# Interleaving the last row pairs of a down projection, and moving the code projection, in an eight-core decoder trunk

## What was changed

In FFN 1 of every tile and FFN 2 of the last tile, row pair 2 takes the group order of row pair 3 (`FIRST_CHUNK_EARLY`), and the groups of the two pairs are issued as: pair 2's first five, pair 3's first five, pair 2's last two, pair 3's last two. `ones` of the first chunk moves from behind pair 3's group 5 to behind pair 2's group 5; the squares of pairs 2 and 3 are taken chunk by chunk and summed chunk by chunk (`chunk_summed`). A bank changes for pair 2. In the mixer the code projection and its evictions go ahead of k's second chunk. The issue of the weight loads is not edited; it still goes through `last_of`, which reads the plan.

```diff
--- before.py
+++ after.py
@@ -78,7 +78,7 @@
 
 
 A, B, C, D_, E_ = range(5)
-DOWN_BANKS = [(6, 7, 2, 3, 5), (0, 1, 4, 5, 7)]
+DOWN_BANKS = [(6, 7, 2, 3, 6), (0, 1, 4, 5, 7)]
 NORM_BANK = 3
 STEADY = [(1, A, True, [(0, 0)]), (2, B, True, [(0, 0)]), (6, A, False, [(0, 1)]), (5, C, True, [(1, 1)]),
           (7, A, False, [(1, 1)]), (3, C, False, [(0, 1)]), (4, A, False, [(1, 0)])]
@@ -91,9 +91,17 @@
 
 def down_plan(t, layer, i):
 
-    if i < 3:
-        return STEADY
-    return SUMS_EARLY if layer == 1 and t + 1 < NT else FIRST_CHUNK_EARLY
+    if layer == 1 and t + 1 < NT:
+        return SUMS_EARLY if i == 3 else STEADY
+    return FIRST_CHUNK_EARLY if i >= 2 else STEADY
+
+
+def down_steps(t, layer):
+
+    steps = [(i, pos) for i in range(4) for pos in range(7)]
+    if down_plan(t, layer, 3) is FIRST_CHUNK_EARLY:
+        steps[14:] = [(i, pos) for part in (range(5), range(5, 7)) for i in (2, 3) for pos in part]
+    return steps
 
 
 def up_kept(t, layer):
@@ -685,7 +693,7 @@
             w = MEM if kind == "mem" else SUB
             late = {}
             if kind in ("mix", "fin"):
-                pe.wait_ge(S["sqsum"], at("sqsum", kind, t, 2))
+                pe.wait_ge(S["sqsum"], at("sqsum", kind, t, 2, c))
                 pe.wait_ge(S["sq"], at("sq", kind, t, c, 3))
                 blocks = [sqacc[:, c, :], sqraw[:, c, 0, :], sqraw[:, c, 1, :]]
             elif adds_squares(kind, t, c):
@@ -791,8 +799,8 @@
             down(t, l)
 
         def down(t, l):
-            for i in range(4):
-                for n, bank, fresh, _ in down_plan(t, l, i):
+            for i, pos in down_steps(t, l):
+                for n, bank, fresh, _ in down_plan(t, l, i)[pos:pos + 1]:
                     b = DOWN_BANKS[i % 2][bank]
                     key = ("dn", t, l, i, n)
                     late = {}
@@ -828,7 +836,7 @@
                     group(key, b, ("x", "update", t, l, i, n),
                           [(banks[b], wv[:, k, :], b_block(n, k), fresh and k == 0, k == 10) for k in range(11)],
                           adds=not fresh, late=late)
-                    if i == 3 and n == 5 and down_plan(t, l, 3) is FIRST_CHUNK_EARLY:
+                    if i == 2 and n == 5 and down_plan(t, l, 3) is FIRST_CHUNK_EARLY:
                         ones("mix" if l == 0 else "fin", t, 0, NORM_BANK)
             turn[0] = 5 if down_plan(t, l, 3) is SUMS_EARLY else 0
 
@@ -870,6 +878,14 @@
                         group(("wf", g, hf), b, (mem_signal(hf), "wf", g, hf),
                               [(banks[b], pmx[:, g, :], wb[:, g, hf * 512:(hf + 1) * 512], True, True)])
 
+        def code(t):
+            wc = v3(weights("code", t), 8, 32)
+            for s in range(2):
+                b = ring()
+                group(("code", t, s), b, ("code", t, s),
+                      [(banks[b][32 * (kc % 4):32 * (kc % 4) + 32, :], wc[:, kc, :], hT[:, kc, sl(s)], kc < 4, kc >= 4)
+                       for kc in range(8)], adds=True)
+
         def mixer(t):
             if t == 0:
                 pe.wait_ge(S["walpha"], 80)
@@ -887,14 +903,10 @@
                     kc_abreast([("q", t, m, 0) for m in range(4)], [("q", t, m, 0) for m in range(4)],
                             lambda m, kc: (wq_[:, kc, m * 128:(m + 1) * 128], hT[:, kc, sl(0)]), 8, ("mix", t, 0),
                                lambda: ones("mix", t, 1))
+                if s == 1:
+                    code(t)
                 for m in range(4):
                     proj(("k", t, m, s), ("k", t, m, s), wk_, m, 8, hT, s)
-            wc = v3(weights("code", t), 8, 32)
-            for s in range(2):
-                b = ring()
-                group(("code", t, s), b, ("code", t, s),
-                      [(banks[b][32 * (kc % 4):32 * (kc % 4) + 32, :], wc[:, kc, :], hT[:, kc, sl(s)], kc < 4, kc >= 4)
-                       for kc in range(8)], adds=True)
 
             def fill(items, b=None):
                 item = next(items, None)
@@ -1118,6 +1130,8 @@
                 act.wait_ge(S["x"], at("x", "update", t, l, i, final_update(t, l, i, half, c), half, c))
             if i == 0:
                 act.wait_ge(S["mm"], at("mm", "ones", *before[0]))
+            elif i == 3:
+                act.wait_ge(S["sqsum"], at("sqsum", kind, t, 2, c))
             else:
                 act.wait_ge(S["sqsum"], at("sqsum", kind, t, i - 1))
             act.activation(out=sqraw[:, c], in_=X(t, c).rearrange("p (a b) n -> p a b n", a=2)[:, :, i, :],
@@ -1205,15 +1219,17 @@
                     n += 4
                 act.wait_ge(S["gated"], at("gated", t, l, "n", n - 1))
             kind = "mix" if l == 0 else "fin"
-            for i in range(4):
-                if i == 3 and down_plan(t, l, 3) is FIRST_CHUNK_EARLY:
+            places = [(i, c) for i in range(4) for c in range(2)]
+            if down_plan(t, l, 3) is FIRST_CHUNK_EARLY:
+                places[4:] = [(2, 0), (3, 0), (2, 1), (3, 1)]
+            for i, c in places:
+                if (i, c) == (3, 0) and down_plan(t, l, 3) is FIRST_CHUNK_EARLY:
                     act.wait_ge(S["rstd"], at("rstd", *last_rest[0]))
                     act.activation(out=lnv[:, 0:1], in_=onesD[:, 0:1], func=AF.Ln).then_inc(S["ln"], tick("ln", kind, t, "table"))
                     act.wait_ge(S["ln"], at("ln", kind, t, "table"))
-                for c in range(2):
-                    down_squares(kind, t, l, i, c)
-                    if (i, c) == (3, 0) and down_plan(t, l, 3) is FIRST_CHUNK_EARLY:
-                        rest(kind, t, 0)
+                down_squares(kind, t, l, i, c)
+                if (i, c) == (3, 0) and down_plan(t, l, 3) is FIRST_CHUNK_EARLY:
+                    rest(kind, t, 0)
             before[0] = (kind, t, 1)
 
         def mem_evict(what, half):
@@ -1428,6 +1444,14 @@
             dve.tensor_tensor(out=sqacc[:], in0=sqacc[:], in1=sqraw[:, :, 0, :], op=ALU.add).then_inc(
                 S["sqsum"], tick("sqsum", kind, t, i))
 
+        def chunk_summed(kind, t, c):
+            dve.wait_ge(S["sq"], at("sq", kind, t, c, 2))
+            dve.tensor_tensor(out=sqraw[:, c, 0, :], in0=sqraw[:, c, 0, :], in1=sqraw[:, c, 1, :], op=ALU.add).then_inc(
+                S["half"], tick("half", kind, t, 2, c))
+            dve.wait_ge(S["half"], at("half", kind, t, 2, c))
+            dve.tensor_tensor(out=sqacc[:, c], in0=sqacc[:, c], in1=sqraw[:, c, 0, :], op=ALU.add).then_inc(
+                S["sqsum"], tick("sqsum", kind, t, 2, c))
+
         def scaled(kind, t, c, lo=0, hi=8):
             w = MEM if kind == "mem" else SUB
             src, dst, by = norm_in(kind, t, c), norm_out(kind, t, c), factor(kind, t, c)
@@ -1593,8 +1617,8 @@
                     for hf in range(2):
                         dve.wait_ge(S[f"xin{c}{hf}"], at(f"xin{c}{hf}", 2 * t + c))
             former = {}
-            for i in range(4):
-                for pos, (n, bank, fresh, blocks) in enumerate(down_plan(t, l, i)):
+            for i, pos in down_steps(t, l):
+                for n, bank, fresh, blocks in down_plan(t, l, i)[pos:pos + 1]:
                     if i == 0:
                         differences_before(t, l, pos)
                     dve.wait_ge(S["mm"], at("mm", "dn", t, l, i, n))
@@ -1609,8 +1633,12 @@
                                                  op0=ALU.mult, op1=ALU.add).then_inc(S["x"], tick("x", *key))
                         AT[("x", "update", t, l, i, n)] = AT[("x",) + key]
                         AT[("x", f"d{l}", t, m, c)] = AT[("x",) + key]
-                    if i > 0 and pos == 1:
+                    if i in (1, 2) and pos == 1:
                         down_summed(kind, t, i - 1)
+                    if i == 3 and pos == 1:
+                        chunk_summed(kind, t, 0)
+                    if i == 3 and pos == (5 if down_plan(t, l, 3) is FIRST_CHUNK_EARLY else 1):
+                        chunk_summed(kind, t, 1)
                     if i < 3 and pos == 4:
                         w2_sums(t, l, i + 1)
                     if i == 3 and 2 <= pos < 6 and down_plan(t, l, 3) is SUMS_EARLY:
@@ -1709,21 +1737,26 @@
 
         def mixer(t):
             kgT, smk, ogT, dfT, t1 = kgT2[t % 2], smk2[t % 2], ogT2[t % 2], dfT2[t % 2], t12[t % 2]
+
+            def code_out():
+                for s in range(2):
+                    key = ("code", t, s)
+                    dve.wait_ge(S["mm"], at("mm", *key))
+                    dve.tensor_scalar(out=aT[:, sl(s)], in0=banks[BANK.get(key, 0)], scalar1=small[:, O_ROW:O_ROW + 1],
+                                      scalar2=None, op0=ALU.add).then_inc(S["code"], tick("code", t, s))
+
             if t > 0:
                 dve.wait_ge(S["out0"], at("out0", t - 1))
                 dve.wait_ge(S["out1"], at("out1", t - 1))
             for s in range(2):
                 if s == 0:
                     scaled("mix", t, 1)
+                else:
+                    code_out()
                 for m in range(4):
```

(5 more changed lines are left out.)

## The computation

```python
D_MODEL, BATCH, SEQ, DEPTH, D_FF = 1024, 8, 4096, 1, 2816

def rmsnorm(x, g):
    r = lax.rsqrt(jnp.mean(x * x, axis=-1, keepdims=True) + EPS)
    return x * r * g

def swiglu(h, w1, w3, w2):
    return (jax.nn.silu(h @ w1) * (h @ w3)) @ w2

x = x + 0.5 * swiglu(rmsnorm(x, ffn1_norm), ffn1_w1, ffn1_w3, ffn1_w2)
h = rmsnorm(x, mix_norm)
q, k, v, r, a_code, u, ga, gb = split_cols(h @ w_in, (512, 512, 1024, 1024, 16, 512, 1024, 1024))
log_a = log_sigmoid(a_code @ w_alpha + b_alpha) / 16
x = x + gated_merge(gla(q, k, v, log_a), r, pooling(u), ga, gb)     # the mixer
x = x + cross_attention(rmsnorm(x, xa_norm), rmsnorm(mem, mem_norm))
x = x + 0.5 * swiglu(rmsnorm(x, ffn2_norm), ffn2_w1, ffn2_w3, ffn2_w2)
return rmsnorm(x, final_norm)
```

## The kernel as it stood

| | before |
|---|---|
| time, median of 3 runs | 3016.4 us (2996.33 to 3352.65) |
| profiled execution: its own time | 3018.44 us |
| its span on the slowest core | 3016.9 us |
| spans of the eight cores | 2989.3 to 3016.9 us |
| TensorE busy | 2959.5 us, 98% |
| VectorE busy | 1906.8 us, 63% |
| ScalarE busy | 1132.7 us, 38% |
| GpSimd busy | 184.6 us, 6% |
| chain that ended last | PE 94%, DVE 3%, DMA 2%, issue 1% |

### One profiled run, no edit

One profiled execution on the slowest core, in us unless ns is written; L12 is line 12 of the kernel. 1 busy time (PEld: TensorE's weight loads), 2 busy tenths in 40 slices (PEclk: granted clock), 3 DMA queues, 4 the chain that ended last, 5 costly groups with the idle time before them and its releaser, 6 DMA issues.

```text
span 3016.9 us, 44757 instructions; the slowest of 8 cores (2989.3 to 3016.9 us)
## 1 busy us (share of the span) xinstructions
PE 2959.5 (98%) x14630; PEld 1384.3 (46%) x14630; DVE 1906.8 (63%) x2705; ACT 1132.7 (38%) x1608; POOL 184.6 (6%) x299
## 2 busy tenths in 40 slices
PE   7999999999999999999999999999999999999997
PEld 3544454444444455444444445444444444544443
DVE  3126477667687447667758646766757754676674
ACT  3121353454134145245324235435423414524431
POOL 1000000100000000010000000010000000001000
PEclk8889999999999999999999999999999999999999
DMA  9579542524874544424445453343445453522343
GB/s 182 93 140 210 110 80 47 150 46 83 203 158 120 120 68 80 120 57 74 131 121 117 149 99 71 57 126 56 84 149 124 115 134 60 95 70 57 69 115 119
DMA packets 47561, 321.19 MB, mean 106 GB/s; under 512 B 5808, under 2 KB 6512, under 8 KB 12144
## 3 DMA queue, kind: packets, MB, share of 16 engines
q0 software_dynamic: 37696, 258.23, 42.7%
q1 hardware_dynamic: 9648, 60.10, 5.5%
HBM read 452.79 MB, written 42.21 MB: 164 GB/s over the span
## 4 chain that ended last, share of the span: by engine, by line
PE 94%; DVE 3%; DMA 2%; issue 1%; ACT 0%; DVEq 0%; SPq 0%; ACTq 0%; POOLq 0%
PE psum_all L662 92%; DMA sb_sloth<-ffn_w 1%; PE psum_all L717 1%; PE psum_all L675 1%; DVE sb_hT L1437 0%; DVE sb_xbuf L1440 0%; DMA sb_xbuf<-x 0%; DVE sb_hT L1440 0%; DVE ov_ga_hi L1878 0%; DVE ov_pwA L1846 0%; DVE ov_pwB L1851 0%; DVE ov_dfT L1855 0%; DVE ov_t L1874 0%; DVE ov_nmx L1896 0%; DVE sb_xbuf L1608 0%
## 5 line engine op out<-in xcount | busy, mean ns | idle before, releaser
L662 PE MATMUL psum_all<-sb_hT,sb_sloth 128*128 128x512 f16 x6368 | 1442.5, 384 | 12.5 <-DMA sb_sloth<-ffn_w 12.2
L662 PEld LDWEIGHTS psum_all<-sb_hT,sb_sloth 128*128 128x128 f16 x6368 | 621.9, 99 | 765.4 <-issue 94.3
L662 PE MATMUL psum_all<-ov_T,sb_sloth 128*128 128x512 f16 x1512 | 346.9, 379 | 0.2
L662 PE MATMUL psum_all<-ov_gated,sb_sloth 128*128 128x512 f16 x1408 | 315.1, 379 | 0.0
L1608 DVE SCALAR_TENSOR_TENSOR sb_xbuf<-psum_all,sb_xbuf 128x512 f32<-128x512 f32 x237 | 161.8, 689 | 236.8 <-PE psum_all L662 236.3
L1123 ACT ACTIVATE ov_sqraw<-sb_xbuf 128x1024 bf16<-128x1024 f32 x64 | 65.0, 1051 | 469.4 <-DVE sb_xbuf L1608 469.4
L1511 DVE TENSOR_TENSOR ov_scratch<-psum_all,ov_scratch 128x1024 f32<-128x1024 f32 x126 | 153.6, 1224 | 121.4 <-PE psum_all L662 120.9
L662 PEld LDWEIGHTS psum_all<-ov_T,sb_sloth 128*128 128x128 f16 x1512 | 147.5, 98 | 179.6 <-issue 16.0
L1445 DVE TENSOR_TENSOR ov_gated<-psum_all,ov_sl 128x512 f16<-128x512 f32 x163 | 111.3, 687 | 177.3 <-PE psum_all L662 143.3
L662 PEld LDWEIGHTS psum_all<-ov_gated,sb_sloth 128*128 128x128 f16 x1408 | 137.8, 98 | 166.1
L1111 ACT ACTIVATE ov_sq<-sb_xbuf 128x2048 bf16<-128x2048 f32 x42 | 79.9, 1909 | 319.5 <-DVE sb_xbuf L1887 243.7
(11 more groups left out here) (204 smaller groups left out, 3237.4 us busy)
## 6 DMA issues: line engine op xcount, KB each, us to landing
sb_sloth<-ffn_w POOLq DMA_DIRECT2D x88, 1024.0 KB, 8.7
sb_sloth<-w_in POOLq DMA_DIRECT2D x44, 1024.0 KB, 9.4
sb_sloth<-w2k POOLq DMA_DIRECT2D x42, 1056.0 KB, 5.4
w2k<-sb_sloth SPq DMA_DIRECT2D x16, 1056.0 KB, 12.1
sb_xbuf<-x SPq DMA_DIRECT2D x14, 1024.0 KB, 17.8
out<-sb_xbuf SPq DMA_DIRECT2D x14, 1024.0 KB, 5.1
sb_sloth<-ffn_w POOLq DMA_DIRECT2D x16, 704.0 KB, 9.5
sb_slot<-w_up_a POOLq DMA_DIRECT2D x8, 1024.0 KB, 8.6
```

What stands on the lines that cost most here:

```text
L662: ins = pe.matmul(o, a, r, start=first, stop=last, skip_group_check=adds)
```

## Measured

Change in run time: +0.84%.

The changed kernel takes 3023.81 us (median of 21 runs), the kernel before, timed beside it, 2997.43 us (median of 21). The ratio is 1.0084, with a 95% interval of 1.0060 to 1.0109: some 25 us slower. In some executions of either kernel the cores of one die run at a clearly lower clock, which the ratio leaves out, and in some others a pair of cores takes a further 20 us, which is why the median before was 3016.4 us over three runs and 2997.43 us over 21.

What follows compares the result with a forecast made beforehand. TensorE was taken to bound the kernel, busy 2959.5 of 3016.9 us. Three tiles at 2.5 us plus about 6 in the first gave about 13 us added to 3016.4, shaded to 3024 us, range 3003 to 3040.

Steps and rivals of the forecast that it cites:

- The early norm wins nothing: At the FFN's handover to the mixer: VectorE still scales the first chunk after the last update; q's wait, 6.7 us in all, stays.
- The code projection's wait goes: Before each mixer's first decay product: the 0.8 us wait for the code's eviction goes, 3.1 us in all.
- k's load goes out 12.5 us later and stalls the mixer: Second tile: issue moves from 1022.75 to 1035.3, load lands at 1043.8, and TensorE stands 2.6 us longer before the mixer.
- The size of that stall: At the mixer's start: 2.6 us longer from loads of 8.5 us; in the first tile, loads of 12.1 us add 3.6 us.
- v's load, sent 2.4 us behind k's: At the mixer's start: v's load follows sooner, raising each such tile's net loss from 1.8 to some 2.5 us.
- The base: Time of the kernel before, taken as 3016.4 us, the median used, at the upper end of its cluster.
- the shading: Whole kernel: from 3016.4 and +13 us the forecast was lowered to 3024 us.
- The strongest counter-case: At the mixer's start: k's load lands in 6 us or less, before the first chunk is scaled; time about 3013 us.

## Afterwards

### Why the prediction was right, and where its sum was short

The change made the kernel 0.84% slower (interval 0.60 to 1.09%), about 25 us. The main cause is the wait for k's weights at the start of each mixer. The interleave moved the last reader of a weight slot five groups later, the load of k's weights that reuses the slot went out 4.2 us and not 16.8 us ahead of the down projection's end, and the mixer asks for k's slot before it starts q, which does not need it. On the slowest core TensorE's wait there rose from 6.7 to 26.4 us, and the matmuls behind it took 9.1 us more. With k's slot asked for behind q's first matmuls, and all else of the change kept, the wait was 6.7 us again and the ratio to the kernel before 1.0007 (0.9962 to 1.0052); with that load made late in the kernel before (the code's 64 KB behind it went late too), the wait was 22.9 us and the median core span 3014.2 us against 2990.6.

- **The early norm wins nothing.** The prediction held that VectorE still scales the first chunk only behind the last group's update, so 1.7 us per tile would stay. Right: with k's wait out of the way 1.67 us stood there in the second tile, 6.7 us in all, as in the kernel before.
- **The code projection's wait goes, 3.1 us.** Right: its line vanished from the waits, also with that half of the change alone, and the median core span then fell by 2.6 us.
- **k's load goes out 12.5 us later and stalls the mixer.** Right in mechanism: the issue, measured against the end of the down projection, moved by 12.6 us.
- **The size of that stall.** The prediction took 8.5 us from issue to landing, and 12.1 in the first tile, and started q at the landing. On the slowest core this load took 9.8 to 10.3 us in all four tiles, and q started another 0.7 us past the landing. The first tile was so over-priced and the other three under-priced; the prediction's sum for the waits comes to some 16 us, the trace shows 19.7. The prediction priced at 0.7 us that v's load, sent 2.4 us behind k's, would press on it. Whether it did is not shown: in the kernel before, core 3's k load took 9.9 to 10.3 us in the last three tiles too, with no other load of that core issued for the next 7.1 us in the second tile, where core 2's took 8.4 to 8.5. The 8.5 us were one core's figure.
- **The term that was missing.** Nothing was set down for the clock. Behind the second tile's wait the granted clock was 0.50, the 1.2 GHz level, and after 6.3 to 6.9 us without a matmul q's first 16 matmuls took 5.35 to 6.36 us against 3.61: 9.1 us in four tiles. With 4.9 us of the wait filled with matmuls on constants, q still starting behind the same load and the DMA engines as full, the 16 matmuls took 3.61 us in 29 of 32 cases (eight cores, four tiles), and the median core span fell by 8.4 us against the changed kernel, so it is the idle time and not the transfers that did it. The Trainium skill's page "TensorE: Matmul & The Clock Gate", section "Loop structure matters more than you think", has this pattern: a long DMA wait between matmuls, there in every turn of a loop, and the next ones run cold. The trace agrees for one wait per tile: 6.28 us of it, then 0.50 of the clock.
- **The base.** The sum was added to 3016.4 us, a median of three at the upper edge of its cluster; over 21 runs it was 2997.43. The forecast of +13, shaded to 3024 us, met 3023.81 us because a base 19 us too high covered a loss some 13 us too small, and the shading, 5 us down from 3029, took the rest. The direction and the mechanism of the stall were right, the clock's 9.1 us, a third of the loss, were not in the sum, and that the time was met so closely was luck.

The strongest counter-case, a load landing within 6 us, did not happen: in the changed kernel the load took 8.2 us or more on every core and in every tile.

One small thing stays open. The changed kernel with k's slot asked for behind q should have kept the code's 3 us; its median core span was only 0.7 us under the kernel before. Whether the new order of the down projection costs the missing 2 us elsewhere was not tried.

### What to carry to other kernels

When the order of work changes, list for each buffer its last reader: a load that waits for that reader moves with it, even where no line of the loads is edited. A wait belongs directly ahead of the first instruction that needs it; here two slots asked for together made q wait for k's weights, and parting them gave back all of the loss. Price an idle stretch of TensorE at its length plus the slow matmuls that can follow it: here 19.7 us of added waiting brought 9.1 us more on the slowest core.

### What the runs showed of the hardware

- The granted clock fell within a single stall of 6.3 us and was back before the next 16 matmuls were over: 0.87 over the idle stretch, 0.50 over the next 4 us, 0.67 over the next 2, then 1.00. The cost differed from tile to tile on one core, 1.7 to 2.8 us for stalls of 6.3 to 6.9 us, and also followed stalls of 4.6 to 5.1 us on other cores (5.0 to 6.6 us for the 16 matmuls). Idle stretches of 1.7 us in the kernel before cost nothing, but one of 1.97 us behind 4.9 us of filling matmuls did. The length alone does not decide: with the load made late in the kernel before, one stall of 4.02 us on core 7 left the clock at 1.00 and the 16 matmuls at 3.61 us, while its other three, of 3.9 to 4.2 us, were followed by 5.0 to 5.9 us.
- The same 1 MB load landed after 8.5 us on core 0 and after 10.7 us on core 4 of one execution, and TensorE's waits ahead of q differed with it: 4.92 and 7.21 us. The page "DMA: Bandwidth & Descriptors" of the Trainium skill, section "Issuing engines are not separate DMA queues", says that transfers of one core share its 16 DMA engines and interleave; in this trace those engines were full (share 0.96 to 1.04) while k's load had the code's and v's behind it. But the kernel before has the same difference without them: in its second tile core 3 sent nothing behind k's load for 7.1 us, and it took 10.3 us, against 8.5 on core 2. So the core's own later loads are not needed for it, and its cause is open.
